# Choosing the first eight experts from 8x8 sums, and moving projections, mod tiles and a weight load

## What was changed

The first eight ids of the first pair come from the best eight keys of each side alone (8x8 sums); the other eight ids follow from the 16x16 sums without those already taken. The first three differential heads' output projections are issued before the last unit is turned, the fourth after it. Two of the eight shift rows move behind the turning of x1, and the spread of the shift is made during the last unit. The first pair's weights are loaded into the place of the first two slots of attention weights once those are used. Each unit now has three mod tiles, and eight tiles stand behind the last unit: two before the norm of y, one after x1, two after the norm of x1, one after h2, two after the later ids. The query is copied before h2 is doubled. The second gate is made after group 1 of the gathered rows. The load of the third pair's weights still waits for all 48 tiles.

```diff
-LATER_TILES = [4, 3, 3, 4, 4, 4, 5, 5]
+MODS_AFTER = {2: 2, 5: 3}
+GATE2_GROUP = 2
...
+            sb("ht_lo_home", [P, KD, T], F32, s)
             w_pq0 = sb("w_pq0", [P, KD, 4, P], F32, s)
...
-        shift_spread = sb("shift_spread", [P, KD, OWN])
+        shift_spread = h_own
...
+            sp.wait_ge(lo_done, V_SPLITS + UNITS - 1)
+            sp.wait_ge(q_rows_mm, UNITS - 1)
+            sp.dma_start(w_pq_sb[0][:, :, :, :], w_pq[0]).then_inc(pq_loaded[0], 16)
             sp.wait_ge(split_used, V_SPLITS + UNITS)
-            for j in range(2):
-                sp.dma_start(w_pq_sb[j][:, :, :, :], w_pq[j]).then_inc(pq_loaded[j], 16)
+            sp.dma_start(w_pq_sb[1][:, :, :, :], w_pq[1]).then_inc(pq_loaded[1], 16)
             sp.wait_ge(ada_step, 2 * ADA_UNITS)
             sp.dma_start(w_pq_sb[2][:, :, :, :], w_pq[2]).then_inc(pq_loaded[2], 16)
...
+            query_copy(0)
             act.wait_ge(h2_ready, 1)
             act.activation(h2[:, :, 1, :], h2[:, :, 0, :], ACT.Copy).then_inc(h2_twice, 1)
-            query_copy(0)
             gates(0)
             query_copy(1)
...
+                if u > N_DIFF:
+                    forget_bias(u - N_DIFF)
                 ada_tile()
...
+                if u == 7:
+                    dve.wait_ge(q_rows_mm, UNITS)
+                    dve.wait_ge(mod_ready, 2)
+                    V.tensor_copy(shift_spread[:, :, :], mod[:, 3, :].unsqueeze(2).to_broadcast([P, KD, OWN])).then_inc(shift_ready, 1)
                 ada_tile()
...
-                if u >= N_DIFF:
-                    forget_bias(u - N_DIFF)
-                if u + 1 < UNITS:
-                    for n in range(LATER_TILES[u] - 3):
-                        ada_tile()
-                if u in (2, 4, 6):
-                    mod_out(u // 2 + 1)
+                if u == N_DIFF:
+                    forget_bias(0)
+                if u in MODS_AFTER:
+                    mod_out(MODS_AFTER[u])
...
-            dve.wait_ge(mod_ready, 3)
-            V.tensor_copy(shift_spread[:, :, :], by_dim(3)).then_inc(shift_ready, 1)
-            for n in range(LATER_TILES[UNITS - 1] - 3):
-                ada_tile()
-            mod_out(5)
+            mod_out(4)
+            ada_tile()
...
             V.scalar_tensor_tensor(x1_rows[:, :], y_gain[:, :], row_stat[:, 2:3], xo[:, :], ALU.mult, ALU.add).then_inc(x1_ready, 1)
+            ada_tile()
             dve.wait_ge(x1_turned, 1)
...
             V.tensor_scalar(rstd_diag[:, :], ident[0:OWN, 0:OWN], row_stat[0:OWN, 5:6], None, ALU.mult).then_inc(rstd_diag_ready, 1)
+            ada_tile()
+            ada_tile()
...
             V.tensor_tensor(h2[:, :, 0, :], h2[:, :, 0, :], by_dim(3), ALU.add).then_inc(h2_ready, 1)
+            ada_tile()
...
+            def early_ids():
+
+                s = lambda p: ps[:, 4, p * P:(p + 1) * P]
+                flat = lambda tile: tile[:, :, :].rearrange("p a b -> p (a b)")
+                square = [P, EARLY, EARLY]
+                dve.wait_ge(key_scores, 1)
+                for p in range(2):
+                    steps.count(V.max(top_v[:, p, 0:8], s(p)))
+                steps.wait()
+                apart()
+                for p in range(2):
+                    steps.count(V.max_index(top_i[:, p, 0:8], top_v[:, p, 0:8], s(p)))
+                steps.count(V.tensor_tensor(early_cand[:, :, :], top_v[:, 0, 0:8].unsqueeze(2).to_broadcast(square),
+                                            top_v[:, 1, 0:8].unsqueeze(1).to_broadcast(square), ALU.add))
+                steps.wait()
+                steps.count(V.tensor_copy(top_f[:, :, 0:8], top_i[:, :, 0:8]))
+                steps.after(V.max(best[:, 0:8], flat(early_cand)))
+                apart()
+                steps.after(V.max_index(pos[:, 0, 0:8], best[:, 0:8], flat(early_cand)))
+                decode(0, 0, EARLY, EARLY)
+                apart()
+                steps.count(V.match_replace(flat(early_left), best[:, 0:8], flat(early_cand), REMOVED))
+                for p in range(2):
+                    steps.count(V.match_replace(left[:, p, :], top_v[:, p, 0:8], s(p), REMOVED))
+                steps.wait()
+                apart()
+                for p in range(2):
+                    steps.count(V.max(top_v[:, p, 8:16], left[:, p, :]))
+                steps.wait()
+                apart()
+                for p in range(2):
+                    steps.count(V.max_index(top_i[:, p, 8:16], top_v[:, p, 8:16], left[:, p, :]))
+                steps.wait()
+                V.tensor_copy(top_f[:, :, 8:16], top_i[:, :, 8:16]).then_inc(level1_done, 1)
+
+            def later_ids():
+
+                flat = lambda tile: tile[:, :, :].rearrange("p a b -> p (a b)")
+                square = [P, TOPK, TOPK]
+                steps.after(V.tensor_tensor(cand[:, :, :], top_v[:, 0, :].unsqueeze(2).to_broadcast(square),
+                                            top_v[:, 1, :].unsqueeze(1).to_broadcast(square), ALU.add))
+                steps.after(V.tensor_copy(cand[:, 0:EARLY, 0:EARLY], early_left[:, :, :]))
+                steps.after(V.max(best[:, 8:16], flat(cand)))
+                apart()
+                V.tensor_scalar(neg_best[:, 0:1], best[:, 0:1], -1.0, None, ALU.mult).then_inc(best_ready, 1)
+                steps.after(V.max_index(pos[:, 0, 8:16], best[:, 8:16], flat(cand)))
+                dve.wait_ge(level1_done, 1)
+                decode(0, EARLY, TOPK, TOPK)
...
+            def decode(j, a, b, side):
+
+                steps.count(V.tensor_scalar(pos[:, 1, a:b], pos[:, 0, a:b], side.bit_length() - 1, None, ALU.logical_shift_right))
+                steps.after(V.tensor_scalar(pos[:, 2, a:b], pos[:, 0, a:b], side - 1, None, ALU.bitwise_and))
                 steps.after(V.tensor_copy(pos_f[:, :, a:b], pos[:, 1:3, a:b]))
-                four = [P, 2, b - a, TOPK]
-                found, key = (match[:, i].rearrange("p (h k) a -> p h k a", h=2)[:, :, a:b, :] for i in range(2))
+                four = [P, 2, b - a, side]
+                found, key = (match[:, i].rearrange("p (h k) a -> p h k a", h=2)[:, :, a:b, 0:side] for i in range(2))
                 steps.after(V.tensor_tensor(found, pos_f[:, :, a:b].unsqueeze(3).to_broadcast(four),
-                                            iota[:, :].unsqueeze(1).unsqueeze(1).to_broadcast(four), ALU.is_equal))
-                dve.wait_ge(level1_done, j + 1)
-                steps.after(V.tensor_tensor(key, found, top_f[:, :, :].unsqueeze(2).to_broadcast(four), ALU.mult))
+                                            iota[:, 0:side].unsqueeze(1).unsqueeze(1).to_broadcast(four), ALU.is_equal))
+                steps.after(V.tensor_tensor(key, found, top_f[:, :, 0:side].unsqueeze(2).to_broadcast(four), ALU.mult))
                 steps.after(V.tensor_reduce(picked[:, :, a:b], key, X_AXIS, ALU.add))
                 V.scalar_tensor_tensor(ids[:, j * TOPK + a:j * TOPK + b], picked[:, 0, a:b], float(P), picked[:, 1, a:b],
...
-            choose(0)
+            early_ids()
+            later_ids()
+            ada_tile()
+            ada_tile()
+            mod_out(5)
+            normed_gates(0)
...
-            project_out(0)
+            for u in range(N_DIFF - 1):
+                project_out(u)
             turn_probs(UNITS - 1)
-            project_out(1)
+            project_out(N_DIFF - 1)
             times_v(UNITS - 1)
-            project_out(2)
-            project_out(N_DIFF - 1)
             project_out(6)
...
-            for k in paired[2:]:
-                done = rows_of(3, shift_spread, k)
-            done.then_inc(shift_mm, 1)
+            for k in paired[2:6]:
+                rows_of(3, shift_spread, k)
...
+            for k in paired[6:]:
+                done = rows_of(3, shift_spread, k)
+            done.then_inc(shift_mm, 1)
```

More of the change, by code:

```diff
@@ L234, in build_layer @@
         best = sb("best", [P, TOPK])
+        early_cand, early_left = (cand_left[:, 4 * i:4 * i + 4, :].rearrange("p a b -> p (a b)").rearrange("p (a b) -> p a b", b=EARLY) for i in range(2))
         pos = sb("pos", [P, 3, TOPK], U32)
@@ L617, in _ @@
                 act.activation(act_sb[:, at], dots[:, at], ACT.Gelu_apprx_tanh).then_inc(gelu_done, 1)
+                if g == GATE2_GROUP - 1:
+                    act.wait_ge(mod_ready, 4)
+                    for k in range(KD):
+                        done = act.activation(gate2_spread[:, k, :], ident[:, :], ACT.Copy, scale=mod[:, 5, k:k + 1])
+                    done.then_inc(gate2_spread_ready, 1)
+                if g == GATE2_GROUP:
+                    act.wait_ge(gate2_mm, 1)
+                    act.activation(gate2[:, :], ps[:, 3, :], ACT.Copy).then_inc(gate2_ready, 1)
                 if g in QUERIED:
@@ L870, in _ @@
             V.scalar_tensor_tensor(x1_rows[:, :], y_gain[:, :], row_stat[:, 2:3], xo[:, :], ALU.mult, ALU.add).then_inc(x1_ready, 1)
+            ada_tile()
             dve.wait_ge(x1_turned, 1)
+            dve.wait_ge(mod_ready, 3)
```

(26 more changed lines are left out.)

## The program it belongs to

```
mod = jax.nn.silu(c) @ w_ada[l] + b_ada[l]            # 6 vectors of 1024
h = rmsnorm(x, g_pre_mix[l]) * (1.0 + sc1) + sh1
x = x + gt1 * rmsnorm(hybrid_mixer(h, ...), g_post_mix[l])
h = rmsnorm(x, g_pre_ffn[l]) * (1.0 + sc2) + sh2
# peer_ffn: 8 heads, 2 x 128 keys, 16 experts per head and token
q = (ht @ w_pq).reshape(T, PEER_HEADS, 2, PEER_HALF_DIM)
s = jnp.einsum('thpd,pnd->thpn', q, sub_keys)
sv, si = lax.top_k(s, PEER_TOPK)                       # 16 of 128, twice
cand = sv[..., 0, :, None] + sv[..., 1, None, :]       # 16 x 16 sums
top_s, top_pos = lax.top_k(cand, PEER_TOPK)
ids = jnp.take_along_axis(cand_id, top_pos, axis=-1)
g = jax.nn.softmax(top_s, axis=-1)
a = jax.nn.gelu(jnp.einsum('chkd,cd->chk', peer_u[ids_c], h_c))
out = jnp.einsum('chk,chkd->cd', g * a, peer_v[ids_c])
x = x + gt2 * rmsnorm(out, g_post_ffn[l])
```

## Where the time went without the edit

| | |
|---|---|
| median of 3 runs | 416.46 us (416.35 to 416.63) |
| profiled execution, its own time | 419.31 us |
| its span, slowest core (all cores 407.3 to 417.5) | 417.5 us |
| PE / DVE / ACT / POOL busy | 303.3 / 254.1 / 94.8 / 83.1 us |
| DMA moved | 123.36 MB, mean 295 GB/s over the span |
| the gathers' queue | 90.55 MB, 65.2% of the 16 engines' span |
| one pair's weights | 2048 KB, 15.2 us from issue to landing (median) |
| chain that ended last | DMA 39%, PE 34%, DVE 14% of the span |

### One profiled run, no edit

One profiled execution on the slowest core, in us unless ns is written; L12 is line 12 of the kernel. 1 busy time (PEld: TensorE's weight loads), 2 busy tenths in 40 slices (PEclk: granted clock), 3 DMA queues, 4 the chain that ended last, 5 costly groups with the idle time before them and its releaser, 6 DMA issues.

```text
span 417.5 us, 3773 instructions; the slowest of 8 cores (407.3 to 417.5 us)
## 1 busy us (share of the span) xinstructions
PE 303.3 (73%) x1316; PEld 185.5 (44%) x1316; DVE 254.1 (61%) x588; ACT 94.8 (23%) x198; POOL 83.1 (20%) x116
## 2 busy tenths in 40 slices
PE   4599979999999799998799393553624455344744
PEld 2448858867888677635785171110201111010210
DVE  1399596457786669734725694488444965444453
ACT  5342313453333525312210110030000200000002
POOL 3021010101023111000452223331413313223000
PEclk9758878898999989988955798765866856668778
DMA  7999999997899973898299999999999999999981
GB/s 204 318 277 340 291 355 324 283 334 223 293 299 255 303 249 124 279 299 306 89 287 331 339 334 345 332 345 340 341 329 334 338 344 331 348 339 343 338 306 29
DMA packets 18146, 123.36 MB, mean 295 GB/s; under 512 B 2542, under 2 KB 2798, under 8 KB 4432
## 3 DMA queue, kind: packets, MB, share of 16 engines
q0 software_dynamic: 13072, 90.55, 65.2%
q1 hardware_dynamic: 4400, 31.90, 24.1%
q10 hardware_dynamic: 656, 0.69, 0.7%
HBM read 122.84 MB, written 0.29 MB: 295 GB/s over the span
## 4 chain that ended last, share of the span: by engine, by line
DMA 39%; PE 34%; DVE 14%; issue 5%; ACT 4%; POOL 3%; POOLq 0%; DVEq 0%; ACTq 0%
DMA uv_rows<-in_peer_uv,ids 35%; PE ps L1005 5%; PE ps L1007 5%; PE ps L1006 5%; DMA a_raw<-in_w_ada 4%; DVE uv_rows L966 3%; PE ps L1287 3%; PE ps L1114 2%; POOL uv_rows L437 2%; PE ps L1088 2%; PE ps L1124 2%; DVE a_raw L674 2%; PE ps L1197 2%; PE ps L1134 2%; PE ps L1146 1%
## 5 line engine op out<-in xcount | busy, mean ns | idle before, releaser
L1287 PE MATMUL ps<-uv_rows,diag 128*64 128x512 f32 x256 | 91.4, 879 | 87.7 <-DVE diag L978 87.7
L966 DVE CUSTOM_DVE_ANT_0 uv_rows<-uv_rows,ps 128x1024 f32<-128x1024 f32 x64 | 77.4, 1221 | 83.2 <-DMA uv_rows<-in_peer_uv,ids 83.1
L437 POOL DMA_INDIRECT uv_rows<-in_peer_uv,ids x64 | 60.2, 940 | 165.8 <-PE ps L1287 112.4
L1287 PEld LDWEIGHTS ps<-uv_rows,diag 128*64 128x64 f32 x256 | 24.4, 199 | 152.4 <-DVE diag L978 102.7
L674 DVE CUSTOM_DVE_ANT_0 a_raw<-a_raw,silu_row 128x1024 f32<-128x1024 f32 x48 | 57.0, 1220 | 4.5 <-DMA a_raw<-in_w_ada 4.5
L617 ACT ACTIVATE act_sb<-dots 128x4 f32<-128x4 f32 (+2 forms) x19 | 3.9, 205 | 169.0 <-DVE dots L966 169.0
L691 DVE TENSOR_TENSOR w_lo<-w_raw,w_hi 128x1024 fp32r<-128x1024 f32 x16 | 19.5, 1221 | 21.4 <-ACT w_hi L476 21.3
L1247 PEld LDWEIGHTS ps<-h,w_pq 128*128 128x128 f32 x192 | 28.2, 239 | 1.6 <-issue 1.6
L393 POOL DMA_DIRECT2D a_raw<-in_w_ada x16 | 8.8, 549 | 100.1 <-DVE mod_sum L674 100.1
L1247 PE MATMUL ps<-h,w_pq 128*128 128x64 f32 x192 | 28.4, 324 | 0.0
L1005 PE MATMUL ps<-ht_hi,w_hi 128*128 128x512 f32 x64 | 26.3, 411 | 0.0
(11 more groups left out here) (241 smaller groups left out, 395.9 us busy)
## 6 DMA issues: line engine op xcount, KB each, us to landing
a_raw<-in_w_ada POOLq DMA_DIRECT2D x16, 1024.0 KB, 9.0
a_raw<-in_w_ada SPq DMA_DIRECT2D x8, 1024.0 KB, 16.1
w_raw<-in_w_kq SPq DMA_DIRECT2D x8, 1024.0 KB, 11.9
w_pq<-in_w_pq SPq DMA_DIRECT2D x4, 2048.0 KB, 15.2
wo_sb<-in_w_o POOLq DMA_DIRECT2D x4, 1024.0 KB, 14.6
w_raw<-in_w_v SPq DMA_DIRECT2D x3, 1024.0 KB, 17.5
xt<-in_xt_in SPq DMA_DIRECT2D x4, 576.0 KB, 7.7
w_raw<-in_w_v SPq DMA_DIRECT2D x2, 512.0 KB, 14.9
```

Source lines behind the costliest of these rows:

```text
L437: pool.indirect_dma_start(uv_rows[:, n % UV_SLOTS, :], None, peer_uv, bass.IndirectOffsetOnAxis(ap=ids[:, n:n + 1], axis=0)).then_inc(uv_l ...
L966: V.tensor_tensor_reduce(uv_rows[:, slot, 0:D], uv_rows[:, slot, 0:D], ps[:, 5:7, :].rearrange("p a n -> p (a n)"), 1.0, 0.0, ALU.mult, AL ...
L1287: done = mm(ps[half * OWN:(half + 1) * OWN, 0, :], diag[:, g % DIAGS, e, :], uv_rows[:, slot, D + half * HALF:D + (half + 1) * HALF], star ...
```

## Expected

The prediction took bytes through the DMA engines to bound the kernel from about 208 us on. It summed 416.5 - 6 (earlier first gather) + 12.3 (late weight loads) = 422.8, less a little, to 422.5 us, range 417.2 to 426.5.

## Measured

Run time went up by 2.8%.

The changed kernel takes 428.21 us (median of four runs, 426.04 to 430.27) against 416.54 us before (416.35 to 416.66): ratio 1.028, 95% interval 1.023 to 1.033, that is 11.7 us slower. The direction was as forecast; the size was forecast as 6 us, with 426.5 us as the upper bound.

What follows compares the result with a forecast made beforehand.

Steps and rivals of the forecast that it cites:

- What bounds the end: From about 208 us on, bytes through the DMA engines bind: busy 0.99 at 340 GB/s, 64 gathers of 67.1 MB taking 197 us.
- the loads of the third and fourth pairs' weights: After the later ids, at about 205 us, 4.2 MB share the engines with the gathers, adding 12.3 us at 340 GB/s.
- The rival, that row slots pace the gathers: Gathers stage: returning slots pace, 4.2 MB fit between gathers, 410.5 us; chance of faster by over 0.2% was 0.14.
- The shorter way from the last unit to the first ids: Before the first gather: work taken off the path to the first ids, with fewer mod tiles starting it 6 us earlier.
- the smaller choice: Selection of the first ids, 6.5 us before: sixteen candidates per side cut to eight, estimated to save 3.0 us.
- the shift rows: Ahead of the turning of x1: a third of 3.31 us of shift rows moves behind it, saving 1.1 us.
- the order of the query copy: On the path to the first ids: copying the query before h2 saves 0.8 us.
- the projections: Output projections issued in the idle 0.4 us before the last head is turned save 0.4 us.
- The step that failed: Attention units: fewer mod tiles in heads 3 to 6 save perhaps 0.7 us.

## Afterwards

### Why the prediction was wrong in size and right in direction

**What bounds the end.** The forecast said that from 208 us on the kernel is bound by the bytes through the DMA engines, so that the end is the first gather plus all bytes behind it. That held: in the changed kernel the engines were busy 0.98 to 1.03 of the stretches from 208 to 300 us. The main cause of the slowdown is that the loads of the third and fourth pairs' weights, 4.2 MB, are issued about 204 us into the kernel instead of 176, because they wait for the last of 48 mod tiles and the change moved the last two of those behind the choice of the ids. They then share full DMA engines with the gathers. The forecast priced this at 12.3 us (4.2 MB at 340 GB/s). Measured: the stage from the first gather to a core's end grew from 213.1 to 224.9 us, 11.8 us; with only these two loads made late the kernel before became 12.1 us longer on one chip; and on that chip the changed kernel with the two loads issued early was 3.8 us faster than the kernel before. Both are by the mean span of the cores at the usual clock (mean granted clock over 0.795), not by the slowest core.

**The rival, that row slots pace the gathers.** The forecast named it as the way to a faster kernel, 410.5 us: the 4.2 MB would fit between the gathers. It did not hold; the kernel became slower. Nor does pacing explain that: with the third pair's weights early and only the fourth's late, TensorE's 16 us wait vanished and the time was still 7.1 us above that with both early. GpSimd did issue no gather for 25 us in the changed kernel, but the eleven gathers issued ahead and the weights kept the DMA engines busy 0.98 of the time while it stood still.

**The shorter way from the last unit to the first ids.** The forecast summed 3.0 us from the smaller choice, 1.1 from the shift rows, 0.8 from the order of the query copy and 0.4 from the projections: 5.3 us. Measured from the end of the last unit's keys to the first gather: 33.6 to 28.2 us, 5.4 us. The choice went from 6.5 to 3.6 us, 2.9 us, and x1 is turned when it is ready, not after six shift rows; the other terms are shown only as a sum.

**The step that failed: the attention units.** The forecast gave them 0.7 us back for fewer mod tiles, a figure that it took from no row. In the first pair of profiled executions they end 2.4 us later instead (168.3 against 165.9 us, means of the cores), so that the first gather starts 3.1 us sooner and not 6. The size of this term is uncertain, as single executions differ by as much: the same changed kernel ended its units at 165.1 us in a later execution on another chip. On a further chip the changed kernel with both loads early or only one ended them at 166.8 and 167.7 us, and the kernel before with both loads late at 165.6 us. No trace shows the 0.7 us.

What I had read past is that mod tiles also pace GpSimd's queue: the bias rows of the forgetting heads stand between mod loads in it, their second block was issued about 10 us later, and VectorE waited for such rows 5.3 us per core instead of 2.4. Within a trace, cores that waited longer ended their units later, by 1.0 to 1.2 us per us of wait. With the rows issued one mod load sooner the wait was gone (0.4 us per core), and the cores at the usual clock were 1.9 and 2.3 us shorter in two pairs of kernels, one pair with both weight loads early and one with both late. In the traces of the first pair the units ended 3.2 us sooner; in those of the second they ended at the same time and the first gather did not move. So the wait is the likely cause and not a shown one, and an effect of the first pair's weights, loaded at about 145 us beside the other loads, was not tried alone.

**The size.** With the measured terms the sum is -3.1 + 11.8 = +8.7 us, or about 425 us: the failed step alone leaves the time inside the forecast's range. The median was 428.2 us. The remaining 3 us are about the 2.8 us by which the traced execution of before lay above its median, and in which stage they lie is open. Measured again on one later chip, the same two kernels were 5.7 us apart in their one undisturbed execution each and 7.3 us by the mean of the cores at the usual clock. On another chip the late loads alone cost 12.1 us, and the rest of the change, with the loads early, gave 3.8 us back, which makes 8.3 us. So part of the 11.7 us belongs to the chip or to the particular executions. The range up to 426.5 us was too narrow for that.

### What to carry to other kernels

Before moving small work out of the way, list what waits for its completion, loads that reuse its memory above all: here two mod tiles of 1.2 us each held 4.2 MB of loads back, out of ten microseconds in which the DMA engines were idle and into the stage that their bytes bound. Where the last stage is bound by bytes, price a change by when that stage starts plus the bytes that fall into it; a wait of a compute engine inside it, here TensorE's 16 us, cost nothing that could be seen while enough transfers were queued, here eleven gathers and two loads of weights. In a queue that mixes loads of different users, changing the pace of one of them moves the others, too; a wait on the last of a counted series deserves a check of whether an earlier count, or another order of the loads, would do.

### What the runs showed of the hardware that I had not expected

Loads on SyncE's queue and gathers on GpSimd's shared the engines about evenly. In the changed kernel's slowest core the third pair's 2.1 MB landed 15.8 us after their issue; at the 310 GB/s of that stretch 4.9 MB moved in that time, so the load had about 43% of them, and the gathers, five of which had been issued before it, with the start of the fourth pair's load the rest. The Trainium skill, "DMA: Bandwidth & Descriptors", section "Queues, rings and completion order", says that each DMA engine goes round the queues that have work, packet by packet; the 43% agree with that. Strict order of issue fits less well, by an estimate: of the 5.2 MB of the five gathers ahead about 1.4 MB had moved by 207.4 us (7.4 us at 192 GB/s), so that 5.9 MB would have had to move before the load had landed, and 4.9 MB did.

Chips differed more than expected: the cores of the kernel before that ran at the usual clock took 415.9 us on one chip and 411.0 us on another (standard errors of 0.5 and 0.4 us if cores are taken as independent), and the gap to the changed kernel was 11.7 us in the first measurement and 5.7 to 7.3 us in the second.
